# A reordered second attention on TensorE, an end with the tokens on the partitions, four modulation slots, and v halves in two column groups

**Trace summary.** The page is one execution under the profiler, slowest core; times in us unless marked ns, Lnnn a source line. Parts: engine busy times, 40 slices in busy tenths (PEclk is TensorE's granted clock), DMA queues, the critical chain, the costliest instruction groups (busy, mean ns, idle before and its releaser), DMA issues.

```text
span 553.2 us, 8379 instructions; the slowest of 8 cores (538.9 to 553.2 us)
## 1 busy us (share of the span) xinstructions
PE 468.3 (85%) x3334; PEld 372.9 (67%) x3334; DVE 352.1 (64%) x722; ACT 212.6 (38%) x398; POOL 118.9 (21%) x153
## 2 busy tenths in 40 slices
PE   7999998999989999999999999899998205934445
PEld 3689985779789999999999999788344201100012
DVE  2575588767788778697777676972444787033432
ACT  5543329866544444445445444441322111000010
POOL 2122010000001110111111111600001887586600
PEclk9699999999999999999999999997699555967677
DMA  8888661019519999999999999799270999999980
GB/s 206 290 218 281 189 214 54 2 56 322 201 47 296 309 304 293 315 302 300 294 297 301 294 289 272 226 319 331 88 222 7 284 297 296 314 303 307 334 288 16
DMA packets 36328, 132.40 MB, mean 239 GB/s; under 512 B 4401, under 2 KB 4801, under 8 KB 36034
## 3 DMA queue, kind: packets, MB, share of 16 engines
q0 software_dynamic: 19008, 71.04, 41.2%
q1 hardware_dynamic: 17136, 60.78, 35.4%
q10 hardware_dynamic: 146, 0.06, 0.1%
HBM read 131.71 MB, written 0.15 MB: 238 GB/s over the span
## 4 chain that ended last, share of the span: by engine, by line
PE 53%; DMA 18%; DVE 11%; POOL 8%; issue 5%; ACT 3%; another core or an unknown queue 1%; POOLq 0%; SPq 0%; DVEq 0%; ACTq 0%
PE psum L997 10%; PE psum L999 9%; PE psum L998 9%; DMA ada_slots<-w_ada 9%; DMA v_rows<-down_experts,expert 7%; POOL u_rows L584 5%; POOL v_rows L584 3%; PE psum L1100 2%; PE psum L1194 2%; PE psum L1387 2%; DVE ada_slots L1451 2%; DMA resid<-x_t 2%; DVE ring_low L1420 2%; PE psum L1086 2%; PE psum L1153 1%
## 5 line engine op out<-in xcount | busy, mean ns | idle before, releaser
L997 PE MATMUL psum<-x_high,w_high 128*128 128x256 f32 (+1 forms) x536 | 153.7, 287 | 3.3 <-DVE x_low L1460 3.0
L999 PE MATMUL psum<-x_high,ring_low 128*128 128x256 f32 (+1 forms) x536 | 152.8, 285 | 0.0
L998 PE MATMUL psum<-x_low,w_high 128*128 128x256 f32 (+1 forms) x536 | 152.7, 285 | 0.0
L1420 DVE TENSOR_TENSOR ring_low<-ring,w_high 128x1024 fp32r<-128x1024 f32 x96 | 116.9, 1224 | 25.1 <-ACT w_high L656 25.0
L656 ACT ACTIVATE w_high<-ring 128x1024 fp32r<-128x1024 f32 x96 | 101.1, 1056 | 61.8 <-PE psum L999 41.9
L997 PEld LDWEIGHTS psum<-x_high,w_high 128*128 128x128 f32 x536 | 102.7, 192 | 6.7 <-issue 4.2
L999 PEld LDWEIGHTS psum<-x_high,ring_low 128*128 128x128 f32 x536 | 102.8, 192 | 0.0
L998 PEld LDWEIGHTS psum<-x_low,w_high 128*128 128x128 f32 x536 | 102.2, 191 | 0.1
L1387 PE MATMUL psum<-v_rows,weighted 128*32 128x512 f32 x128 | 50.4, 812 | 59.0 <-DMA v_rows<-down_experts,expert 29.3
L1451 DVE CUSTOM_DVE_ANT_0 ada_slots<-ada_slots,cond 128x1024 f32<-128x1024 f32 x48 | 58.7, 1223 | 33.5 <-DMA ada_slots<-w_ada 33.5
L1387 PEld LDWEIGHTS psum<-v_rows,weighted 128*32 128x32 f32 x128 | 11.1, 135 | 97.9 <-issue 72.7
(11 more groups left out here) (286 smaller groups left out, 611.8 us busy)
## 6 DMA issues: line engine op xcount, KB each, us to landing
ring<-weights SPq DMA_DIRECT2D x110, 512.0 KB, 6.7
ada_slots<-w_ada POOLq DMA_DIRECT2D x48, 512.0 KB, 7.0
late<-weights POOLq DMA_DIRECT2D x12, 512.0 KB, 14.8
ring<-weights_q SPq DMA_DIRECT2D x4, 384.0 KB, 5.7
q_tiles<-weights_q POOLq DMA_DIRECT2D x4, 384.0 KB, 6.1
real_rows<-bias_line POOLq DMA_DIRECT2D x1, 1468.5 KB, 9.6
small_sb<-small POOLq DMA_DIRECT2D x1, 1280.0 KB, 12.5
resid<-x_t SPq DMA_DIRECT2D x2, 544.0 KB, 10.1
```

The source lines that it names most:

```text
L997: nc.tensor.matmul(b[:, 0:n], cut_cols(high, c), xh, start=(c == 0), stop=False)
L998: nc.tensor.matmul(b[:, 0:n], cut_cols(high, c), xl, start=False, stop=False)
L999: ins = nc.tensor.matmul(b[:, 0:n], cut_cols(low, c), xh, start=False, stop=(c == DC - 1))
L1420: nc.vector.tensor_tensor(ring_low[:, u % RING, :], ring[:, u % RING, :], w_high[:, u % HIGHS, :].bitcast(F32), ALU.subtract).then_inc(s[" ...
```

**Timings so far.**

| | us |
|---|---|
| runs of the kernel before | 552.22, 556.49, 571.29 |
| median | 556.49 |
| the profiled execution's own time | 554.98 |
| its span (slowest core, 7) | 553.2 |
| spans of the eight cores | 538.9 to 553.2 |
| TensorE busy in the span | 468.3 (85%) |
| VectorE, ScalarE, GpSimd busy | 352.1, 212.6, 118.9 |
| mean DMA rate | 239 GB/s |

**Task.**

```python
mod = c_act @ w_ada[l] + b_ada[l]
sh_a, sc_a, g_a, sh_f, sc_f, g_f = jnp.split(mod, N_MOD, axis=-1)
h = modulate(rmsnorm(x), sh_a, sc_a)
proj = h @ w_in[l]
o_a = windowed_gqa(qa, ka, va, swa_sink[l])
o_b = latent_attention(q_lat, kv_lat, k_rope_raw, ...)
mixed = jnp.concatenate([rmsnorm(o_a, ...), rmsnorm(o_b, ...)], axis=-1)
x = x + g_a[:, None, :] * (mixed @ w_out[l])
h = modulate(rmsnorm(x), sh_f, sc_f)
x = x + g_f[:, None, :] * peer(h, ...)
return rmsnorm(x, final_norm)
```

**Patch.**

1. Modulation. Four slots for `w_ada` in place of two (two at the end of SBUF), and another distribution of the 48 products over VectorE's steps: 28 in the first 20 of the 22 gate/up steps and none in the last two (before 27 in 22), 14 in the down product (before 15).
2. Start of the down product. The banks of the down chunks move on by one (`out_bank`), and TensorE waits for 21 of 22 activations ahead of it instead of 22.
3. Second attention: TensorE's order, and with it VectorE's and ScalarE's. The `stay_warm` ahead of the folds and the double fold of chunks 4 and 5 go. The second half of the output product runs without the sum in its middle.
4. Down rows: the second half of pick j goes to column group (j + 2) mod 4.
5. The end: ahead of the picks, residual, gate and final gain are turned into rows (four groups of 32 tokens, each with 256 of the 1024 columns); at the end four matmuls add the row groups, the norm needs one factor per partition, and the output is [128, 256].

The diff, cut to its core:

```diff
+            def ada_slot(j):
+                return (ada_slots, more_ada_slots)[j % ADA_SLOTS // 2][:, j % 2, :]
...
-                pool.wait_ge(s["ada_used"], j - 1)
-                pool.dma_start(ada_slots[:, j % 2, :], w_ada[j]).then_inc(ada_landed[j % 2], 16)
+                if j >= ADA_SLOTS:
+                    pool.wait_ge(s["ada_used"], j - ADA_SLOTS + 1)
+                pool.dma_start(ada_slot(j), w_ada[j]).then_inc(ada_landed[j % ADA_SLOTS], 16)
...
-                modulation(2 if j % 4 == 3 else 1)
+                if j < FC - 2:
+                    modulation(2 if j % 5 in (1, 3) else 1)
...
-            pe.wait_ge(s["ffn_act_set"], FC)
+            pe.wait_ge(s["ffn_act_set"], FC - 1)
...
+            def out_bank(r):
+                return bank[(r + (R_DOWN <= r < R_KV2)) % 4]
...
             for c in range(4, DC):
                 own_layer(T_OUT2 + c, c, mixed2, [bank[5], bank[6]], D, alone=True)
-                if c == 5:
-                    pe.wait_ge(s["rstd_set"], 8)
-                    sum_half(1)
+            pe.wait_ge(s["rstd_set"], 8)
+            sum_half(1)
...
+            def turn_rows(dst, src):
+                for c in range(DC):
+                    g, k = divmod(c, 2)
+                    ins = nc.tensor.matmul(dst[g * OWN:(g + 1) * OWN, k * P:(k + 1) * P], src[:, c, :], ident[:, :], start=True, stop=True)
+                ins.then_inc(s["rows_turned"], 1)
...
-                rows = slice(j % GROUPS * OWN, (j % GROUPS + 1) * OWN)
                 for half in range(2):
-                    ins = nc.tensor.matmul(acc_banks[half][rows, :], weighted[:, j, :], v_rows[:, j % V_SLOTS, 512 * half:512 * (half + 1)],
+                    g = (j + 2 * half) % GROUPS
+                    ins = nc.tensor.matmul(acc_banks[half][g * OWN:(g + 1) * OWN, :], weighted[:, j, :], v_rows[:, j % V_SLOTS, 512 * half:512 * (half + 1)],
...
-            fold(bank[3], acc_sb, range(DC)).then_inc(s["folded"], 1)
-            sum_own(OWN)
+            for g in range(GROUPS):
+                ins = nc.tensor.matmul(bank[3][g * OWN:(g + 1) * OWN, 0:ROW], cst2("same_token"), acc_sb[:, g * ROW:(g + 1) * ROW], start=True, stop=True)
+            ins.then_inc(s["folded"], 1)
+            pe.wait_ge(s["own_squared"], 4)
+            nc.tensor.matmul(bank[0][:, ROW:ROW + 1], same_token_4[:, :, :].rearrange("p g n -> p (g n)"), row_square[:, :],
+                             start=True, stop=True).then_inc(s["norm_summed"], 1)
```

More of the change, by code:

```diff
@@ L388, in build @@
         own_add = put("own_add", [P, DC, OWN])
-        result = put("result", [P, DC, OWN])
         assert top[0] <= squares_at
+        assert top[0] <= squares_at
+        top[0] = up_keys_at
+        resid_rows, gate_rows, final_rows, result = (put(n, [P, ROW]) for n in ("resid_rows", "gate_rows", "final_rows", "result"))
+        gate_wide, final_wide = (put(n, [P, DC, OWN]) for n in ("gate_wide", "final_wide"))
+        same_token_4 = put("same_token_4", [P, GROUPS, OWN])
+        row_square = put("row_square", [P, 1])
+        row_factor = put("row_factor", [P, 1])
+        assert top[0] <= end
         weighted = put("weighted", [P, PICKS, OWN], ada_at + D)
@@ L902, in _ @@
             nc.scalar.activation(acc_sb[:, 0:512], acc_banks[0][:, :], ACT.Copy).then_inc(s["acc_set"], 1)
-            factors(own_features)
+            factors((row_factor, bank[0][:, ROW:ROW + 1], 1, D))
         @block.tensor
@@ L1264, in own_scores, with make_values @@
                 ins.then_inc(s["own_scores_done"], 1)
+            def make_values(t):
+                ins = nc.tensor.matmul(bank[2 + t][:, :], v2_kv[:, t * P:(t + 1) * P], weights_of("v_up"), start=True, stop=True)
+                if t:
+                    ins.then_inc(s["values_made"], 1)
+            pe.wait_ge(s["proj_evacuated"], R_KV2 + KV_V + 1 - N_QK1)
+            for t in range(2):
+                ins = nc.tensor.transpose(bank[3][:, t * P:(t + 1) * P], kv2[:, KV_V, t * P:(t + 1) * P], ident[:, :])
+            ins.then_inc(s["v2_turned"], 1)
+            pe.wait_ge(s["wide_q_set"], 2)
+            fold(bank[6], wide_q, (4, 5)).then_inc(s["q_folded"], 1)
+            fold(bank[5], wide_q, range(4)).then_inc(s["q_folded"], 1)
+            make_values(0)
+            pe.wait_ge(s["rstd_set"], 6)
+            sum_squares(bank[6][:, N2:N2 + OWN], [squares[:, 1, c * OWN:(c + 1) * OWN] for c in range(QR_C)])
+            pe.wait_ge(s["own_q_set"], 1)
+            nc.tensor.matmul(bank[5][:, N2:N2 + 4 * OWN], cst2("rot64"), own_q[:, :, :].rearrange("p c n -> p (c n)"),
+                             start=True, stop=True).then_inc(s["rot_done"], 1)
+            w_rope = weights_of("q_rope").rearrange("p (c a n) -> p c a n", c=QR_C, a=2)
+            for a in range(2):
+                for c in range(QR_C):
+                    ins = nc.tensor.matmul(bank[7][:, a * OWN:(a + 1) * OWN], w_rope[:, c, a, :], v2_q[:, c, :], start=(c == 0), stop=(c == QR_C - 1))
+            ins.then_inc(s["q_rope_made"], 1)
+            pe.wait_ge(s["v2_set"], 1)
+            make_values(1)
             pe.wait_ge(s["rope_set"], 2)
@@ L1272, in _ @@
                              start=True, stop=True).then_inc(s["rot_done"], 1)
-            pe.wait_ge(s["proj_evacuated"], R_KV2 + KV_V + 1 - N_QK1)
-            for t in range(2):
-                ins = nc.tensor.transpose(bank[3][:, t * P:(t + 1) * P], kv2[:, KV_V, t * P:(t + 1) * P], ident[:, :])
-            ins.then_inc(s["v2_turned"], 1)
-            pe.wait_ge(s["q_abs_set"], 1)
-            pe.wait_ge(s["rope_set"], 3)
-            own_scores(2)
-            own_scores(3)
-            for t in range(2):
-                if t:
-                    pe.wait_ge(s["v2_set"], 1)
-                ins = nc.tensor.matmul(bank[2 + t][:, :], v2_kv[:, t * P:(t + 1) * P], weights_of("v_up"), start=True, stop=True)
-            ins.then_inc(s["values_made"], 1)
+            pe.wait_ge(s["k_rope_set"], 1)
+            for h in range(HEADS):
+                for c in range(QR_C):
+                    ins = nc.tensor.matmul(bank[0][:, h * OWN:(h + 1) * OWN], up_keys[:, h, c, :], v2_q[:, c, :], start=(c == 0), stop=(c == QR_C - 1))
+            ins.then_inc(s["q_abs_made"], 1)
             def own_turn_probs(u):
```

151 lines of the change are left out of this document (79 added, 72 removed).

**Forecast.** Bounds: TensorE and DMA almost level before 352 us, waits and half clock in the second attention, DMA in the gathers, then a final chain. 555.0 - 2.5 - 7.5 - 3.6 = 541.4, stated as 541.5 us; range 535 to 549.

**After the run.** Run time went down by 2.8%.

| | before | after |
|---|---|---|
| runs, us | 552.22, 554.15, 556.49, 559.33, 571.29 | 537.37, 539.88, 540.12, 540.25, 570.40 |
| median | 556.49 | 540.12 |
| the profiled execution, its span | 554.98, 553.2 (core 7) | 540.12, 538.3 (core 5) |

The changed kernel takes 0.972 of the time before, 95% interval [0.966, 0.978].

The account below looks back on a forecast made before the run.

Parts of the forecast that it names:

- attention stretch: From the end of the last modulated x_low to wide_out in the second attention: 7.5 us less, bounds 3.7 and 12.2.
- the gathers: Expert row gathers, DMA-limited: 24 added matmuls and six ScalarE copies cost 0, without cover under 3 us; 115 us stay.
- Modulation and down start: Before 352 us: TensorE's holes close with four w_ada slots and an earlier down product; 2.5 us, bounds 0.5 and 3.
- Starved ring: Rival in gate/up: more fetches in flight slow ring landings to 10.2 us; 547 us, chance 0.12 shared with gains gathers swallow.
- An equal share for the two queues: Within the ring rival: each queue gets 148 GB/s while modulations wait, and the ring falls short of its 179 GB/s.
- Second attention: New TensorE order puts values, ropes and first scores ahead of q_abs, covering softmax; 7.5 us, bounds 3.7 and 12.2.
- The walk at the full clock: TensorE followed from 375.1 us without a clock fall: wide_out at about 395.8 instead of 407.96, 12.2 us gained.
- slows scores 2 and 3, attend and the first output half by about 4.5 us: Second attention: assumed cost of a clock fall in or right behind q_abs; this forecast case had chance 0.47.
- Distance to the first gather: From wide_out to the first gather everything keeps its distance; no change forecast.
- The two rivals of a long fall: Clock falls at 379 us as before: 545 us, chance 0.2; or stays low to the query: 566 us, chance 0.04.
- The last row: Last pick's halves in two column groups: 1.91 to 1.05 us, 0.86 saved; by strict program order only 0.43.
- The end: After the picks: fold -1.5, square and sum -0.5, result -0.45, norm -0.25 us; sign 7.7 us from last v matmul to span's end.

Follow-up runs that it names:

- e5: The changed kernel run again unmodified, ScalarE's copies of the turned rows still early; runs 538.6, 539.7, 541.6 us.
- e6: Changed kernel with ScalarE's three copies of the turned rows moved behind its last gelu; runs 534.9, 535.5, 536.4 us, 0.967 of before.
- e10: Changed kernel with late copies and both halves of a down row back in one column group; 533.8 us, single run on another chip.
- e3: Kernel before with only the two-group down-row halves and the new end; no total given, gathers 123.9 and 121.9 us on cores 1 and 3.
- e9: Changed kernel with the first value product moved from behind the folds to behind q_rope; no total given, last modulated x_low to wide_out 27.8 to 35.5 us.
- e11: Changed kernel, copies early, gate and final rows turned three times (56 matmuls instead of 24); 544 to 548 us on another chip.
- e8: Kernel before with three more 512-column filler matmuls; last modulated x_low to wide_out 34.9 to 36.4 us on five cores, 43.7 to 43.8 on three.

**Why the prediction was right in its sum, and where it wasn't.**

The time, 540.1 us, lies 1.4 us under the 541.5 predicted. That is closer than the steps were, and by luck. The attention stretch gave 1.5 us more than forecast, the gathers 4.2 and the way to the first gather 1.1 less, and a start 4.4 us earlier, which is no part of the change, covers the rest: without it the slowest core would have given 544.5 us, 3 us above the forecast.

**Modulation and down start: as predicted.** 2.8 us on the two slowest cores against 2.5. The sum by waits named 1.1 for silu_sb, 0.7 for ring_low, 0.4 and 0.3, and all these are gone. Core 0 gained most (holes 6.8 to 1.0 us), as said.

**Starved ring: didn't happen.** The landing of a ring tile went from 6.3 to 7.1 us over the eight cores to 7.0 to 8.5 (6.7 to 8.4 on core 7), not to 10.2, far from the 11.7 from which it would decide, and DMA at a busy share of 0.96 (0.95 before) moved 307 GB/s: the 296 that I had taken for all there is was no ceiling. An equal share for the two queues of 148 GB/s each, my estimate from the Trainium skill's rule that an engine goes round between its queues (DMA: Bandwidth & Descriptors, Queues, rings and completion order), would have opened holes; there are none. The working took both queues as always full, but by the prediction's own numbers `w_ada` asks for 1.4 tiles of 0.52 MB in 5.86 us, an estimate of 125 GB/s, and leaves the ring the rest of the 307.

**Second attention: the mechanism was right, the clock's term mis-sized.** The walk at the full clock put the stretch at 39.5 - 12.2 = 27.3 us; cores without a fall show 27.7. Most cores do fall in or right behind q_abs, as forecast: 52 of the 64 with this order, from 2.5 us ahead of the end of `up_keys` to 0.8 us behind it. The term that failed is "slows scores 2 and 3, attend and the first output half by about 4.5 us": a fall lasts 3.4 or 6.8 us of this stretch and costs 1.2 or 2.8. So the stretch takes 28.9 us on most cores, not 32.5. (12.2 less 4.5 is 7.7; the prediction carries 7.5 into its sum.)

**Distance to the first gather: nearly.** 19.0 us on five cores of eight, as on core 7 before, but 20.1 on core 5, which has 6.8 us at the clock 0.50 in it, and 19.9 on core 7. The two rivals of a long fall, from 379 us as before or down to the query, didn't come: no fall in this order lasted over 6.8 us within the stretch.

**The gathers: this step failed.** "Added ahead of them: 24 small matmuls, six copies on ScalarE ... Cost 0; without cover under 3 us" and "so 115 us stay". The cost is 3.6 to 4.2 us (e5 against e6). I had costed the added work by its own duration and looked for the wait that covers it, and hadn't asked what stands behind it in order: ScalarE's first gelu, behind it VectorE's `weigh` and `find_experts(1)`, behind that the 29th gather, and DMA, the limit of the stage, has only 28 gathers to work off meanwhile. And the step allows nothing for the 24 matmuls themselves, which took 26.5 and 28.2 us on the two slowest cores. The sign was there: the earlier trace rows hold a wait of 5.84 us on "issue" within the gathers, and core 5 before shows more, TensorE ahead of the keys' product and VectorE ahead of `find_experts(1)`:

```profile
434.86 1.10 PE L1374 MATMUL psum<-late,query 128*32 128x128 f32 x16 [8.47 <-issue]
```
```profile
459.17 0.50 DVE L1842 MAX8 top_v<-psum 128x8 f32<-128x128 f32 x2 [10.31 <-remote]
```

**The last row: as predicted.** 1.05 us a pick, and 0.85 us (8.95 - 8.1) between one group and two in e10, against 0.86. The four records of core 5's last pick start at 530.691, 530.698, 531.145 and 531.151 us, two by two. By the rule that matmuls start and end strictly in program order (the Trainium skill, TensorE: Matmul & The Clock Gate, Part 3) it would have been 0.43; the trace doesn't bear it out for these matmuls in different column groups.

**The end: as predicted.** 2.7 us. The fold gave 1.56 (2.20 to 0.64) where I took 1.5. The sign that I had named for it, 7.7 us from the last v matmul's end, contradicts my own terms, which give 9.3 - 2.7 = 6.6, and 6.6 it is.

**What to carry to other kernels.**

Work that is short and whose result is needed late is free only if nothing urgent stands behind it on any in-order engine: for each wait added, write down the queue behind the waiting instruction until the resource that limits the stage. Put the consumer of such work at the end of its engine's queue, even where the producer has to stay early. When small matmuls run between waits, price the clock too: here about half of what the better order won in its stretch was the clock that it kept.

**What the runs showed of the hardware.**

**Instructions come slowly during the gathers, on some cores.** In five profiles with the rows turned ahead of the picks and copied early (after, e3, e5, e9, e11: 40 cores) eleven cores took 22 to 33 us for a piece of work that takes 2.5 to 6 us on most; their gathers took 120.0 to 127 us. Core 0 of e3, where ScalarE itself was 25 us late, took 118.8; the other 28 took 108.3 to 117.8. In the four profiles with late copies (32 cores) no gathers took over 117.9 us. It was one die or the other, hardly both, from run to run. It ended 39 to 44 us after the first gather, whatever the number of matmuls. On seven of the eleven cores GpSimd's 28th gather was held up too, by 5.7 to 6.6 us, and came 0.2 to 0.3 us behind TensorE's last slow matmul (451.39 and 451.12 us on core 5); on the other four it had come earlier, 34 to 36 us after the first. It isn't new with the change: on core 5 of the kernel before the 28th gather was held up by 4.9 us and came 39.9 us after the first, as on these seven (39.7 to 40.3). The Trainium skill (Runtime: NRT & Kernel Launch, Instruction fetch mechanics) tells that instructions are refilled in blocks of 16 KB, mostly hidden; such packets are in the trace, one at 408.1 and the next at 460.4 us on core 5, but none moves there from 410 to 459 us, and the DMA view has the gathers' queue alone:

```profile
q0 software_dynamic: 3767, 13.74, 92.2%
```

So no refill in flight covers that time. What holds the engines up is open, as is what picks the die.

**The length of the attention stretch follows its time at the granted clock 0.50** to 0.2 us over the 88 cores of the two orders (the table behind e8).
